# A fused diffusion block on 8 cores: q of block 1 of head 0, its constant added by ScalarE and its rotation done by GpSimd

**Profile.** One profiled execution on the slowest core, in us unless ns is written; L12 is line 12 of the kernel. 1 busy time (PEld: TensorE's weight loads), 2 busy tenths in 40 slices (PEclk: granted clock), 3 DMA queues, 4 the chain that ended last, 5 costly groups with the idle time before them and its releaser, 6 DMA issues.

```text
span 816.5 us, 15018 instructions; the slowest of 8 cores (814.5 to 816.5 us)
## 1 busy us (share of the span) xinstructions
PE 781.3 (96%) x4688; PEld 426.6 (52%) x4688; DVE 455.0 (56%) x788; ACT 412.9 (51%) x885; POOL 326.8 (40%) x415
## 2 busy tenths in 40 slices
PE   2599989999999999999999999999999999999997
PEld 2347637665666667555544455544444444444443
DVE  3358997777787888754524669941111111111676
ACT  6958667677758766876546652321111111111444
POOL 4012568644772667156613376524243412211000
PEclk9999999999999999999999999999999999999999
DMA  8998339145125222661176050002244212210595
GB/s 229 173 204 201 57 59 158 28 68 84 34 40 95 49 40 41 116 105 27 14 124 161 1 85 20 2 26 56 75 103 76 72 34 52 52 51 1 192 302 227
DMA packets 50077, 72.14 MB, mean 88 GB/s; under 512 B 36560, under 2 KB 36688, under 8 KB 48592
## 3 DMA queue, kind: packets, MB, share of 16 engines
q0 software_dynamic: 5760, 29.62, 21.9%
q1 hardware_dynamic: 44096, 41.29, 19.2%
q10 hardware_dynamic: 144, 0.26, 0.1%
HBM read 84.00 MB, written 8.40 MB: 113 GB/s over the span
## 4 chain that ended last, share of the span: by engine, by line
PE 93%; DMA 3%; DVE 1%; issue 1%; ACT 1%; SPq 0%; POOL 0%; DVEq 0%; ACTq 0%; POOLq 0%
PE ps L374 63%; PE ps L594 10%; PE ps L758 7%; PE ps L639 5%; DMA sb_wm<-wm 2%; PE ps L656 2%; PE ps L724 2%; PE ps L674 1%; PE ps L473 1%; DMA sb_xs<-x 1%; PE ps L859 1%; DVE sb_S L1461 0%; PE ps L524 0%; PE ps L445 0%; ACT sb_hcT L959 0%
## 5 line engine op out<-in xcount | busy, mean ns | idle before, releaser
L1668 DVE TENSOR_TENSOR sb_sga<-ps,sb_sga 128x512 f32<-128x512 f32 x32 | 22.1, 692 | 179.4 <-ACT sb_sgb L1255 179.4
L374 PE MATMUL ps<-sb_hxT,sb_w4s 128*128 128x512 bf16 x512 | 115.7, 379 | 0.0
L1254 ACT ACTIVATE sb_sga<-ps 128x512 f32<-128x512 f32 x32 | 19.1, 597 | 179.2 <-PE ps L374 179.2
L1881 POOL TENSOR_TENSOR sb_mT<-sb_sga,sb_sgb 128x512 bf16<-128x512 f32 x32 | 40.5, 1265 | 159.4 <-DVE sb_sgb L1669 159.4
L594 PE MATMUL ps<-sb_hxT,sb_wh 128*128 128x512 bf16 x384 | 89.7, 379 | 0.0
L374 PEld LDWEIGHTS ps<-sb_hxT,sb_w4s 128*128 128x128 bf16 x512 | 50.0, 98 | 60.2
L1734 POOL TENSOR_TENSOR sb_qfb<-sb_q,sb_qdec 128x256 bf16<-128x256 bf16 x64 | 43.3, 677 | 66.7 <-DVE sb_kS L1450 44.3
L1406 DVE TENSOR_TENSOR sb_rtmp<-ps,sb_rope 128x512 f32<-128x512 f32 x108 | 68.6, 684 | 1.1 <-PE ps L594 0.5
L1714 POOL TENSOR_TENSOR sb_k<-sb_rtmp 128x512 bf16<-128x512 f32 x32 | 40.9, 1294 | 62.6 <-DVE sb_rtmp L1403 32.5
L374 PE MATMUL ps<-sb_hxT,sb_wZ 128*128 128x512 bf16 x256 | 60.5, 379 | 0.0
L374 PE MATMUL ps<-sb_yaT,sb_w4s 128*128 128x512 bf16 x256 | 60.5, 379 | 0.0
(11 more groups left out here) (189 smaller groups left out, 1440.2 us busy)
## 6 DMA issues: line engine op xcount, KB each, us to landing
sb_xs<-x SPq DMA_DIRECT2D x32, 512.0 KB, 7.1
sb_wh<-wh POOLq DMA_DIRECT2D x16, 512.0 KB, 9.2
sb_w4s<-w POOLq DMA_DIRECT2D x8, 1024.0 KB, 10.4
y<-sb_xs SPq DMA_DIRECT2D x15, 512.0 KB, 3.5
sb_wm<-wm POOLq DMA_DIRECT2D x12, 512.0 KB, 15.8
sb_wst<-wout SPq DMA_DIRECT2D x8, 512.0 KB, 8.3
sb_wU<-wB POOLq DMA_DIRECT2D x1, 2048.0 KB, 16.0
sb_wV<-wB POOLq DMA_DIRECT2D x1, 2048.0 KB, 17.0
```

Source lines behind the costliest of these rows:

```text
L374: last = pe.matmul(out, l, r, start=(i == 0), stop=(i == len(pairs) - 1))
L1668: dve.tensor_tensor(out=sga[n % 2][:], in0=ps[base + 2][:], in1=sga[n % 2][:], op=ALU.mult)
L1881: pool.tensor_tensor(out=mT[:, dtile, tb * 512:(tb + 1) * 512], in0=sga[n % 2][:], in1=sgb[n % 2][:], op=ALU.add).then_inc(m_done.sem, 1)
```

**Timings so far.**

| what | value |
|---|---|
| median of 3 runs | 818.5 us (817.71 to 975.29) |
| profiled execution | 817.56 us, span 816.5 us |
| spans of the 8 cores | 814.5 to 816.5 us |
| granted TensorE clock | 0.996 to 0.999 |
| TensorE busy | 781.3 us, 96% of the span |
| VectorE / ScalarE / GpSimd busy | 455.0 / 412.9 / 326.8 us |
| TensorE's share of the chain that ended last | 93% |

**Reference program.**

```python
hx = rms_norm(x, norm_g) * (1 + sc_x) + sh_x            # (2048, 1024) for each sample
q, k, v, z_a, u, v_g, z_b, g_a, g_b = split_columns(hx @ w_in)
qh, kh = axial_rope(to_heads(q) * 256 ** -0.5), axial_rope(to_heads(k))      # 4 heads of 256
# axial_rope: t1, t2 = halves of a head; (t1 cos - t2 sin, t1 sin + t2 cos)
ret_f = retention_scan(qh, kh, vh, lg_f, state_f, True)        # chunks of 128: scores in the chunk, state across
ret_b = retention_scan(reversed qh, kh, vh, lg_b, state_b, False)            # the same from the end to the front
y_a = head_group_norm(ret_f + ret_b) * silu(z_a)
y_b = chunk_spatial_gating(u, v_g, ...) * silu(z_b)
out = rms_norm(x + gt_x * ((sigmoid(g_a) * (y_a @ w_proj_a) + sigmoid(g_b) * (y_b @ w_proj_b)) @ w_out))
```

**Patch.** VectorE no longer takes part in the rotation of q of block 1 of head 0. ScalarE adds the constant to `raw[1]` in place, in two passes, before the sweep. GpSimd does the four multiplications into a new buffer `rq` and the addition and subtraction, in two halves inside the sweep, and it does its first three scaled q tiles (`pool_qfb`) after all rotations of q. Before each half, and before the scaled tiles, it waits for a key copy of VectorE. The key copies of blocks 1 and 0 move from the steps of chunks 11 and 6 to those of chunks 10 and 5, and the multiplications for block 3 to chunks 11, 9, 8 and 7. The buffer `rq` lies where the weights of the last modulation columns are loaded later, so that load waits for the rotation.

```diff
--- before.py
+++ after.py
@@ -158,6 +158,7 @@
     xb += [m.take(f"xb{i}", [128, D], BF16) for i in range(4, 8)]
     xs += [m.take(f"xs{i}", [128, D], F32) for i in range(4, 8)]
     xs.append(xs_last)
+    rq = Cursor(nc, ya_at + 8192).take("rq", [128, 2, 512], F32)
     zst = Cursor(nc, misc_at + 15360).take("zst", [128, 4, 512], F32)
     m = Cursor(nc, rtmp_at)
     wm = [m.take(f"wm{i}", [128, 2, 8, 128], BF16) for i in range(4)] * 2
@@ -236,7 +237,10 @@
     qk_order = raw_units + [(0, 2, "k"), (0, 3, "k"), (0, 2, "q"), (0, 3, "q")] + qk_units[8:]
     rope_units = [(0, b, "k") for b in blocks] + [(0, b, "q") for b in (0, 2, 3, 1)] + qk_units[8:]
     unshifted = raw_units + [(0, 2, "k")]
-    rope_halves = [u + (f,) for u in rope_units for f in range(2)]
+    rope_halves = [u + (f,) for u in rope_units for f in range(2) if u != (0, 1, "q")]
+    i = rope_halves.index((0, 0, "q", 1)) + 1
+    rope_sums = (rope_halves[:i] + [(0, 1, "q", 0), (0, 2, "q", 0), (0, 2, "q", 1), (0, 1, "q", 1)]
+                 + rope_halves[i + 2:])
 
     hx_dve = {0: (0, 2, 4, 6), 2: (0, 1, 2, 4, 5, 6), 3: (0, 1, 4, 5), 4: (0, 1, 2, 3)}
     x_slot = list(range(8)) + [0, 1, 2, 3, 0, 1, 4, 8, 2, 3]
@@ -294,7 +298,7 @@
     mod_mm = ev("mod_mm", [0, 1, 2, 3, 4, 5, 6, 7, "bias", 8, 9, 10, 11])
     ab_done = ev("ab_done", [(w, j) for j in range(4) for w in ("scale", "weights")] + ["wz"]
                  + [("shift", j) for j in range(4, 8)] + ["bias"])
-    raw_out = ev("raw_out", ["q0lo", "q0hi", "q1lo", "q1hi", "z0", "z1", "z2", "z3"])
+    raw_out = ev("raw_out", ["q0lo", "q0hi", "q1lo", "q1hi", "z0", "z1", "z2", "z3", "q1"])
     hxd_done = ev("hxd_done", [(b, kt) for b in (0, 2, 3, 4) for kt in hx_dve[b]])
     hxa_done = ev("hxa_done", [(b, kt) for b in (0, 2, 3, 4) for kt in range(8) if kt not in hx_dve[b]])
     t8_done = ev("t8_done", range(2))
@@ -305,7 +309,8 @@
 
     qk_mm = ev("qk_mm", qk_order)
     rope_mul = ev("rope_mul", rope_halves)
-    rope_add = ev("rope_add", rope_halves)
+    rope_add = ev("rope_add", rope_sums)
+    q1_mul = ev("q1_mul", range(2))
     v_mm = ev("v_mm", vhalves)
     v_out = ev("v_out", vhalves)
     ctx_mm = ev("ctx_mm", [(h, j) for h in heads for j in range(2)])
@@ -930,6 +935,15 @@
 
         act.wait_ge(z_mm.sem, z_mm[0, n])
         act.activation(out=zst[:, n, :], in_=ps[zraw_bank(n)][:], func=AF.Copy).then_inc(raw_out.sem, 1)
+
+    def act_bias_q1(act):
+
+        act.wait_ge(raw_out.sem, raw_out["q1hi"])
+        act.wait_ge(ab_done.sem, ab_done["bias"])
+        for half in range(2):
+            last = act.activation(out=raw[1][:, half, :], in_=raw[1][:, half, :], func=AF.Identity,
+                                  bias=kqz[:, 2 + half:3 + half])
+        last.then_inc(raw_out.sem, 1)
 
     def act_rows(act, kt):
 
@@ -1140,6 +1154,7 @@
         act_root(act, 16)
         act_hx(act, 3, 0)
         act_hx(act, 3, 1)
+        act_bias_q1(act)
         act_v(act, 0, 3, 0)
         act_hx(act, 4, 1)
         act_v(act, 0, 3, 1)
@@ -1572,12 +1587,12 @@
         dve_s0(dve, h, 0)
         for c in range(NT - 1, 0, -1):
             dve_sb(dve, h, c)
-            if c in ((11, 6) if h == 0 else (11, 7)):
-                dve_kb(dve, h, 1 if c == 11 else 0)
-            elif h == 0 and c >= 2:
-                b = (1, 3, 2)[(c >= 7) + (c >= 12)]
-                f, half = divmod({2: 15, 3: 10, 1: 5}[b] - c, 2)
-                dve_rope_part(dve, 0, b, "q", f, half)
+            if c in ((10, 5) if h == 0 else (11, 7)):
+                dve_kb(dve, h, 1 if c >= 10 else 0)
+            elif h == 0 and c >= 12:
+                dve_rope_part(dve, 0, 2, "q", *divmod(15 - c, 2))
+            elif h == 0 and c >= 7:
+                dve_rope_part(dve, 0, 3, "q", *divmod((11, 9, 8, 7).index(c), 2))
 
     def dve_forward(dve, h, b):
         c = 4 * b
@@ -1718,6 +1733,20 @@
         pool_rope_half(pool, h, b, s, 0)
         pool_rope_half(pool, h, b, s, 1)
 
+    def pool_q1_half(pool, f):
+
+        if f == 0:
+            pool.wait_ge(raw_out.sem, raw_out["q1"])
+            pool.wait_ge(rope_set.sem, rope_set[1])
+        else:
+            pool.wait_ge(rope_add.sem, rope_add[0, 1, "q", 0])
+        trig = [rope[:, i, 512:1024] for i in range(2)]
+        pool.tensor_tensor(out=rq[:, 0, :], in0=raw[1][:, 0, :], in1=trig[f], op=ALU.mult)
+        pool.tensor_tensor(out=rq[:, 1, :], in0=raw[1][:, 1, :], in1=trig[1 - f], op=ALU.mult).then_inc(q1_mul.sem, 1)
+        pool.wait_ge(q1_mul.sem, q1_mul[f])
+        pool.tensor_tensor(out=qs[slot(0, 1)][:, f, :], in0=rq[:, 0, :], in1=rq[:, 1, :],
+                           op=(ALU.subtract, ALU.add)[f]).then_inc(rope_add.sem, 1)
+
     def pool_qfb(pool, h, c):
         b, i = divmod(c, 4)
         q = qs[slot(h, b)][:, :, i * 128:(i + 1) * 128]
@@ -1725,8 +1754,8 @@
             pool.wait_ge(rope_add.sem, rope_add[h, 3 if h > 0 else 0, "q", 1])
             if h == 0:
                 pool.wait_ge(dec_done.sem, dec_done[0])
-        if (h, c) == (0, 4):
-            pool.wait_ge(rope_add.sem, rope_add[0, 1, "q", 1])
+        if h == 0 and c in (4, 12):
+            pool.wait_ge(rope_add.sem, rope_add[0, c // 4, "q", 1])
         if c >= 3:
             pool.wait_ge(o_mm.sem, o_mm[h, c - 3])
         elif h > 0:
@@ -1795,15 +1824,17 @@
             pool.wait_ge(d_kn[3].sem, d_kn[3][0])
             pool_wh(pool, 1, 1)
             pool_wh(pool, 1, 2)
-            pool_rope_half(pool, 0, 2, "q", 0)
-            pool_qfb(pool, 0, 0)
-            pool_rope_half(pool, 0, 2, "q", 1)
-            pool_qfb(pool, 0, 1)
+            pool.wait_ge(kb_out.sem, kb_out[0, 2])
+            pool_q1_half(pool, 0)
+            pool_rope(pool, 0, 2, "q")
             pool.wait_ge(qk_mm.sem, qk_mm[0, 3, "q"])
             pool_wh(pool, 1, 0)
+            pool.wait_ge(kb_out.sem, kb_out[0, 1])
+            pool_q1_half(pool, 1)
             pool_rope(pool, 0, 3, "q")
-            pool_qfb(pool, 0, 2)
-            pool_rope(pool, 0, 1, "q")
+            pool.wait_ge(kb_out.sem, kb_out[0, 0])
+            for c in range(3):
+                pool_qfb(pool, 0, c)
         elif h < H - 1:
             pool.wait_ge(ctx_mm.sem, ctx_mm[h, 1])
             for s in (1, 0, 2):
@@ -1819,6 +1850,7 @@
         if h < H - 1:
             pool_wh(pool, h + 1, 3)
             if h == 0:
+                pool.wait_ge(rope_add.sem, rope_add[0, 1, "q", 1])
                 for j in range(8, 12):
                     pool_wm(pool, j)
         else:
```

**Estimate beforehand.** TensorE bounds nearly all stretches but waits for VectorE at the end of head 0's back sweep. Saving 2.6 us from 818.5, with other runs a little under that, gave 815.5 us, range 813.3 to 818.0.

**Outcome.** The kernel needs nearly the same time, 0.44% less.

The changed kernel takes 814.83 us (median of 5 runs, 813.95 to 815.77) against 818.5 us; the ratio to the kernel before is 0.9956, 95% interval 0.9945 to 0.9967. That is 3.6 us less (0.44% of 818.5), with 2.7 to 4.5 us as the interval. The forecast was 815.5 us.

The account below looks back on a forecast made before the run.

Parts of the forecast that it names:

- The last steps fall to TensorE's pace: End of head 0's back sweep: from chunk 3's product, three 1.08 us steps; first forward product at 115.2 instead of 117.78.
- The key copy of block 0 still takes 1.13 us, so the product of chunk 3 starts about where it did: Head 0's back sweep: copy starts about 110.2, takes 1.13 us; chunk 3's product starts near 111.35, as today.
- The copies' new steps and GpSimd's waits for them: Head 0's back sweep: block 0's key copy moves one step later, after chunk 5's update; no gain counted, waits not mentioned.
- ScalarE's additions fit into its idle time: Ahead of v of block 3: two additions fall into ScalarE's 3.48 us of idle time and cost nothing.
- GpSimd has room for four multiplications: In the sweep: four at 1.27 us, about 5.1 us; rotations end about 111.5, three q tiles about 115.5, before first use.
- The gain reaches the end: Behind the sweep: TensorE hardly waits there, so the 2.6 us saved should reach the kernel's end.
- The way to the other side, GpSimd stretching the key copies: In the sweep: nearly gapless GpSimd delays q tiles or stretches copies; 1 to 2 us more, 819.5 us; no separate chance given.

**Why the prediction was right, and where its sum was short.**

The main cause is that VectorE set the pace of the last steps of head 0's back sweep, and its four passes over the raw q of block 1 are gone from them. The sweep went from 21.22 to 17.79 us (median of eight cores), and with those passes moved alone, the key copies slow and in their old steps, it took 18.97 us: 2.25 of the 3.43 us. The other 1.18 us came with VectorE's key copies, which took 0.48 us in their new steps and with GpSimd waiting for them, in place of 1.14 and 1.13.

- *The last steps fall to TensorE's pace.* Right. The forecast had 3.85 us from the product of chunk 3 to the first forward product; the trace has 3.79 us, from 6.32.
- *The key copy of block 0 still takes 1.13 us, so the product of chunk 3 starts about where it did.* This is the term that was mis-sized. Both copies took 0.48 us, and that product started 14.08 us into the sweep, not the forecast 14.81 (14.92 before). It is nearly all of what the sum lacked: 2.6 us forecast, 3.43 us found. The copy of block 0 was 0.65 us shorter and, behind a faster copy of block 1, began 0.42 us sooner than forecast; against that, 0.36 us passed between its end and the product, where the sum had next to nothing. The 1.13 us was the 0.48 us of the copy and 0.65 us of waiting for GpSimd's addition, which ended 0.29 us before the copy did. The row at hand was taken for the cost of the instruction; the 16 key copies of that trace have a median of 0.48 us, which would have told that it was not.
- *The copies' new steps and GpSimd's waits for them.* The forecast gave them no gain. With them alone, and the passes left on VectorE, the sweep took 20.58 us, 0.64 us less than before, though the passes then took 4.65 us in place of 3.99; on top of the moved passes they are worth 1.18 us (18.97 to 17.79).
- *ScalarE's additions fit into its idle time.* The trace agrees: they took 1.34 us from 82.14, and ScalarE still stood idle for 1.75 us before the v of block 3.
- *GpSimd has room for four multiplications.* Right: with them left out the sweep took 17.78 or 17.79 us on every core, no less. In the changed kernel GpSimd ended the rotations at 110.87 (forecast 111.5) and its q tiles at 114.65 (forecast 115.5), before TensorE first used one at 116.81.
- *The gain reaches the end.* Right: what lies behind the sweep took 698.84 us before and 698.87 after. The total was forecast at 815.5 us and measured at 814.83. The sum itself gives 815.9 (818.5 less 2.6); the other 0.4 us was taken off because some runs of the kernel before were a little faster. So a part of the closeness owes nothing to the account of the change.
- *The way to the other side, GpSimd stretching the key copies.* It did not come, because of one wait. Without GpSimd's three waits for key copies the copy of block 1 took 2.96 us behind two multiplications, TensorE stood 2.29 us behind it, and the kernel took 817.83 us, 0.9997 (0.9987 to 1.0007) of the time before. With only the wait for the copy of block 1 kept it took 814.48 us, 0.996 (0.9946 to 0.9973). The forecast named this way, at 1 to 2 us above the time before. Without the waits it did come, and took back the whole gain and no more; the forecast did not see that the wait in the diff is what stands against it.

The effects do not add up: with the passes moved and no waits, the copies' new steps gave a sweep of 20.62 to 21.35 us (median 21.24), against 18.97 us with the old steps. In the new steps the copy of block 1 met GpSimd's multiplications.

The sweep is still 1.15 us above fifteen steps at TensorE's 1.08 us and the scores (16.64 us). GpSimd's multiplications are not the reason, as leaving them out changed nothing. What most likely sets them is VectorE, which in the middle of the sweep does one update and one multiplication every 1.26 us (104.56 to 105.82 on the slowest core), longer than TensorE's 1.08 us; taking more multiplications from it was not tried.

**What to carry to other kernels.**

An engine that is busy for half the span can be the limit of one stretch: take busy time stretch by stretch, and ask there which engine has no gap. Before a row's duration goes into a sum, compare it with the same instruction elsewhere in the trace: here 1.13 and 2.96 us against a median of 0.48 were waiting, and the row of the engine beside it, which ended 0.29 us earlier, showed for what. When work goes from VectorE to GpSimd, the free time of GpSimd is the smaller question: long GpSimd instructions over SBUF must not start where a short, urgent VectorE copy is due, and one semaphore that costs GpSimd 0.56 us can save 3.4 us of the whole (817.83 us without it, 814.48 us with it).

**What the runs showed of the hardware.**

- A VectorE bf16 key copy takes 0.48 us by itself. Where it began during an f32 addition of GpSimd that had most of its time still to run, it took 1.12 to 1.41 us and ended 0.28 or 0.29 us after the addition. With GpSimd's waits for key copies left out it took 2.95 to 2.97 us on all eight cores: it began 0.15 to 0.17 us before the first of two multiplications of GpSimd (104.62 and 104.78 on the slowest core) and ended 0.28 or 0.29 us after the second. The Trainium skill, "SBUF — State Buffer", section "Who interferes with whom", says that the one that issues first has the shared ports for its whole instruction and the other blocks. By the starts in the profile the copy was first, and it stood behind both multiplications all the same, so here the measurement differs from that rule.
- Why it stood behind both is open. A semaphore wait between GpSimd's instructions is not needed for a copy to get in between them: in the kernel before, the q tile behind the addition waits for none, and the copy (102.79 to 103.93) ended inside the tile's 0.87 us (0.66 or 0.67 without it). In the changed kernel a copy began 0.16 us before the end of an addition of GpSimd and took only 0.48 us; the next addition took 1.49 us in place of 1.27. A key copy that began in the last 0.14 us of GpSimd's issue of a load, as the copy of 2.96 us did, took 0.48 us where no multiplication followed.
- VectorE's multiplications of the other blocks, which read one operand from PSUM and one from SBUF, took 0.68 to 0.70 us in this sweep beside GpSimd as without it, while the pass with both inputs in SBUF went from 0.74 to 1.38 or 1.39 us in the kernel before, and to 1.73 us with the copies in their new steps and the passes left on VectorE.
